# Scan, gather and end of a decoder layer rebuilt, and four of eighteen expert transfers a loop pass issued by ScalarE

**Profiler page.** How to read it: one execution, slowest core, us unless ns; L and a number is a source line. 1 busy time by engine, 2 the same in 40 slices (tenths; PEclk the granted TensorE clock), 3 DMA queues, 4 the chain that set the end, 5 groups by cost and what they waited for, 6 DMA issues and landing times.

```text
span 1486.0 us, 19617 instructions
## 1 busy us (share of the span) xinstructions
PE 1411.4 (95%) x7839; PEld 837.9 (56%) x7839; DVE 538.0 (36%) x934; ACT 367.2 (25%) x546; POOL 78.5 (5%) x132
## 2 busy tenths in 40 slices
PE   6999888699999899999999999999999999999996
PEld 6988878577889774444444444444444444444442
DVE  5666766666755441221222212122122221212212
ACT  5774565336445430100000000010000000001001
POOL 1110000000060000000000000000000000000000
PEclk9999989899999989999999999999999999999998
DMA  6433323335585478999999999999999999999994
GB/s 209 143 114 118 118 80 112 108 104 213 170 304 194 180 320 325 426 427 427 430 428 426 430 428 426 430 428 426 430 428 426 430 428 427 430 428 427 430 428 193
DMA packets 65451, 477.36 MB, mean 321 GB/s; under 512 B 5664, under 2 KB 6816, under 8 KB 40704
## 3 DMA queue, kind: packets, MB, share of 16 engines
q1 hardware_dynamic: 64560, 473.74, 78.1%
q0 software_dynamic: 848, 3.02, 0.6%
HBM read 475.68 MB, written 1.05 MB: 321 GB/s over the span
## 4 chain that ended last, share of the span: by engine, by line
PE 80%; DVE 2%; issue 2%; ACT 2%; DMA 1%; DVEq 0%; ACTq 0%
PE bank L806 30%; PE bank L816 15%; PE bank L493 15%; PE bank L830 9%; PE bank L878 5%; PE bank L858 1%; PE bank L840 1%; PE bank L606 1%; DMA raw<-in_w_gate 1%; DVE w_lo L1283 1%; ACT w_hi L934 0%; PE bank L849 0%; PE bank L679 0%; PE bank L867 0%; PE bank L657 0%
## 5 line engine op out<-in xcount | busy, mean ns | idle before, releaser
L806 PE MATMUL bank<-ring,xe 128*64 128x512 f32 x2048 | 448.6, 596 | 0.8 <-DVE xe L1771 0.8
L806 PEld LDWEIGHTS bank<-ring,xe 128*64 128x64 f32 x2048 | 144.6, 137 | 299.9 <-issue 298.9
L816 PE MATMUL bank<-ring,ae 128*64 128x512 f32 x1024 | 225.2, 592 | 0.0
L1283 DVE TENSOR_TENSOR w_lo<-raw,w_hi 128x2048 fp32r<-128x2048 f32 (+1 forms) x66 | 153.4, 2329 | 74.4 <-ACT w_hi L934 74.1
L1765 DVE TENSOR_TENSOR h<-bank,h 128x512 f32<-128x512 f32 x128 | 82.5, 686 | 255.6 <-PE bank L878 255.6
L493 PE MATMUL bank<-xta,w_hi 128*128 128x256 f32 x912 | 172.8, 290 | 0.4 <-issue 0.4
L1753 DVE TENSOR_SCALAR gg<-bank 128x512 f32<-128x512 f32 x32 | 22.1, 692 | 379.2 <-PE bank L806 379.2
L816 PEld LDWEIGHTS bank<-ring,ae 128*64 128x64 f32 x1024 | 73.4, 137 | 146.4 <-issue 145.8
L493 PEld LDWEIGHTS bank<-xta,w_hi 128*128 128x128 f32 x912 | 144.7, 194 | 3.1 <-issue 2.2
L830 PEld LDWEIGHTS bank<-sel,u 128*128 128x128 f32 x1024 | 127.4, 202 | 23.8 <-issue 22.7
L1224 ACT ACTIVATE gs<-gg 128x512 f32<-128x512 f32 x32 | 20.2, 630 | 462.3 <-DVE gg L1753 462.3
(11 more groups left out here) (288 smaller groups left out, 1298.0 us busy)
## 6 DMA issues: line engine op xcount, KB each, us to landing
ring<-in_w_gu SPq DMA_DIRECT2D x128, 2048.0 KB, 23.5
ring<-in_w_dn SPq DMA_DIRECT2D x64, 2048.0 KB, 22.6
raw<-in_w_in SPq DMA_DIRECT2D x24, 1024.0 KB, 5.1
raw<-in_w_ssm_o SPq DMA_DIRECT2D x8, 1024.0 KB, 5.0
raw<-in_w_gate SPq DMA_DIRECT2D x8, 1024.0 KB, 5.2
raw<-in_w_ckv SPq DMA_DIRECT2D x8, 1024.0 KB, 5.5
raw<-in_w_attn_o SPq DMA_DIRECT2D x4, 1024.0 KB, 5.1
raw<-in_w_out SPq DMA_DIRECT2D x4, 1024.0 KB, 5.2
```

What stands on the lines that cost most here:

```text
L806: res = mm(bank[b][SLOTS * n:SLOTS * n + SLOTS, :], xe[:, 2 * k + kk, :], w[:, at:at + TN], start=False, stop=k == GU_TILES - 1 and kk == ...
L816: res = mm(bank[2][SLOTS * n:SLOTS * n + SLOTS, :], ae[:, 4 * q + kk, :], ring[m % RING][:, cols], start=False, stop=q == DN_TILES - 1 and ...
L1283: V.tensor_tensor(w_lo[t % HL][:, :, 0:width], raw[t % RAW][:, :, 0:width], w_hi[t % HL][:, :, 0:width].bitcast(F32), ALU.subtract).then_i ...
```

**Old kernel.**

| what | before |
|---|---|
| time, median of 3 (lowest to highest) | 1488.81 us (1487.17 to 1489.86) |
| the profiled execution's own time, and its span | 1487.92 us, 1486.0 us |
| granted TensorE clock, mean | 0.977 |
| TensorE busy (PE) | 1411.4 us, 95% |
| VectorE (DVE), ScalarE (ACT), GpSimd (POOL) busy | 538.0, 367.2, 78.5 us |
| TensorE busy in 80 to 160, 160 to 240 and 240 to 320 us | 73.05, 70.86, 63.55 us of 80 each |
| TensorE busy in 900 to 1100 us | 199.32 us of 200 |
| DMA share in 900 to 1100 us | 1.01 |
| moved by DMA | 477.36 MB, mean 321 GB/s |

**Task.**

```python
# scan, per head (32 heads, 4 groups of 8, chunks of 128 tokens)
a_cum = jnp.cumsum(a, axis=-1)
seg = a_cum[..., :, None] - a_cum[..., None, :]
lmat = jnp.exp(jnp.where(causal, seg, -jnp.inf))
cb = jnp.einsum('bclgn,bcsgn->bgcls', cc, bc)
y_diag = jnp.einsum('bgcls,bgrcls,bcsgrp->bclgrp', cb, lmat, xdt)
...
y_off = jnp.einsum('bclgn,cbgrpn,bgrcl->bclgrp', cc, prev, jnp.exp(a_cum))
y = (y + xs * d_skip[:, None]).reshape(bsz, seq, D_INNER) * jax.nn.silu(z)
yf = yf * lax.rsqrt(jnp.mean(yf * yf, axis=-1, keepdims=True) + RMS_EPS)   # per group of 512
...
# experts: gate is zero for the experts that a token did not choose
for e in range(N_EXPERTS):
    gu = t @ w_gu[e] + b_gu[e]                      # w_gu[e] is 1024 x 2048
    g, up = jnp.split(gu, 2, axis=-1)
    g, up = jnp.minimum(g, 7.0), jnp.clip(up, -7.0, 7.0)
    act = (up + 1.0) * (g * jax.nn.sigmoid(1.702 * g))
    y = y + gate[:, e:e + 1] * (act @ w_dn[e] + b_dn[e])   # w_dn[e] is 1024 x 1024
return rmsnorm(h + y, final_norm_w)
```

**Change tried.** In the scan, TensorE makes the cumulated decays once, turned, GpSimd stores them to device memory, and loads them back spread over 128 partitions for 8 heads at a time; the differences and exponentials then work in place. The gate product moves from GpSimd to VectorE, the scaling of the attention's probabilities too, and the group norm's factor is applied per token behind the output product. The gather makes token rows first and turns them. ScalarE issues the refills of the two down slots in two of the three turns of a pass. The last expert tile comes in two halves, and the output norm goes by halves of the tokens. Its core:

```diff
-    out += [x(3)[1], x(3)[0]] + so(1) + so(2)
+    out += [x(3)[0]] + so(1) + [x(3)[1]] + so(2)
...
-        z = LAST_TILE["x", g] + 2
+        z = LAST_TILE["x", g] + 1
         put(z + 1, "xt", g)
         put(z + 2, "state", g)
-        for q in range(4):
-            put(z + 1 + q, "decays", g, q)
-            put(z + 2 + q, "y", g, q)
-        put(z + 6, "norm", g)
+        for c in range(NT):
+            put(z + c, "gaps", g, c)
+            put(z + 1 + c, "masked", g, c)
+            put(z + 2 + c, "y", g, c)
+        ready = max(z + 5, LAST_TILE["so", (g - 1, 1)]) if g else z + 5
+        put(ready, "yparts", g)
+        put(ready + 2, "norm", g)
...
+BY_SCALAR = [TILES * i + GU_TILES + GU_TILES + q for i in range(UNROLL - 1) for q in range(DN_TILES)]
...
+        cte = put("cte", [P, GH, P])
+        gm = [put(f"gm{c}", [P, GH, P]) for c in range(NT)]
+        acum_t = put("acum_t", [SH, NT, P])
+        scratch = nc.dram_tensor("decay_rows", (SG, NT, GH, P), F32, kind="Internal").ap()
...
-                    refill(u, j, experts)
+                    if j not in BY_SCALAR:
+                        refill(u, j, experts)
             experts = [expert_of(end * UNROLL + i) for i in range(2)]
-            for j in range(2 * TILES - RING):
+            for j in range(2 * TILES - RING - 1):
                 refill(end, j, experts)
+            j = 2 * TILES - RING - 1
+            wait_tiles(sp, end * (UNROLL * TILES) + (j + 1))
+            for part in range(2):
+                cols = slice(2 * D * part, 2 * D * part + 2 * D)
+                sp.dma_start(ring[j % RING][:, cols], w_dn[experts[1], DN_TILES - 1, :, cols]
+                             ).then_inc(S(f"last_half{part}_loaded"), 16)
...
-                       skip_group_check=True).then_inc(S("bank4_full"), 1)
+                       skip_group_check=True)
+                    for c in range(NT):
+                        res = mm(bank[4][0:SH, (c + 1) * P:(c + 2) * P], a_t[:, c, :], upto[:, :], start=False, stop=True,
+                                 skip_group_check=True)
+                    res.then_inc(S("bank4_full"), 1)
...
-                elif what == "decays":
-                    g, q = arg
-                    c, half = divmod(q, 2)
-                    use.claim(4)
-                    for i in range(4):
-                        head = GH * g + 4 * half + i
-                        res = mm(bank[4][:, i * P:(i + 1) * P], a_t[:, c, head:head + 1].to_broadcast([P, P]),
-                                 upto[:, :], start=i == 0, stop=True, skip_group_check=True)
-                    res.then_inc(S("bank4_full"), 1)
-                    use.next(4)
+                elif what in ("gaps", "masked", "yparts"):
+                    pass
...
-                    pe.wait_ge(S("ysq_made"), g + 1)
+                    pe.wait_ge(S("ysq_added"), g + 1)
                     use.claim(5)
-                    for m in range(TK):
-                        res = mm(bank[5][:, 0:T], ones[:, :], ysq[:, m, :], start=m == 0, stop=m == TK - 1)
+                    for c in range(NT):
+                        res = mm(bank[5][:, c:c + 1], ysq[:, 0, c * P:(c + 1) * P], ones[:, 0:1], start=c == 0, stop=True,
+                                 skip_group_check=True)
...
-                for k in range(KD):
-                    rows_of = slice(2 * P * (k // 2) + k % 2, 2 * P * (k // 2) + 2 * P, 2)
-                    for c in range(NT):
-                        res = mm(bank[4][:, k * SLOTS:(k + 1) * SLOTS], u2[:, c, rows_of], sel[:, c, :],
-                                 start=k == 0 and c == 0, stop=c == 1, skip_group_check=True)
+                for c in range(NT):
+                    for n in range(2):
+                        res = mm(bank[4][SLOTS * n:SLOTS * n + SLOTS, :], sel[:, c, :], u2[:, c, TN * n:TN * n + TN],
+                                 start=c == 0, stop=c == 1, skip_group_check=True)
                 res.then_inc(S("gathered"), 1)
+
+            def turn_rows(nth):
+
+                pe.wait_ge(S("xg_made"), nth)
+                for j in range(TK):
+                    first_col = 2 * P * (j // 2) + j % 2
+                    res = tr(bank[4][:, j * P:(j + 1) * P], xg[:, first_col:2 * P * (j // 2) + 2 * P:2], ident[:, :])
+                res.then_inc(S("rows_turned"), 1)
...
-            for q in range(DN_TILES):
+            for q in range(DN_TILES - 1):
                 down_tile(end, TILES + GU_TILES + q, q)
+            w = ring[(2 * TILES - 1) % RING]
+            for kk in range(4):
+                if kk % 2 == 0:
+                    pe.wait_ge(S(f"last_half{kk // 2}_loaded"), 16)
+                for n in range(2):
+                    cols = slice(D * kk + TN * n, D * kk + TN * n + TN)
+                    res = mm(bank[2][SLOTS * n:SLOTS * n + SLOTS, :], ae[:, 4 * (DN_TILES - 1) + kk, :], w[:, cols],
+                             start=False, stop=kk == 3, skip_group_check=True)
+            res.then_inc(S("moe_tiles"), 1)
+            pe.wait_ge(S("oex_made"), end * UNROLL + 2)
+            pe.wait_ge(S("back_made"), end * UNROLL + 2)
+            pe.wait_ge(S("up_clamped"), end * UNROLL + 2)
+            pe.wait_ge(S("tokens_added"), end * (2 * UNROLL) + 3)
             for c in range(NT):
-                combine(end * UNROLL + 2, c)
+                for n in range(2):
+                    r = slice(SLOTS * n, SLOTS * n + SLOTS)
+                    res = mm(bank[6 + n if c == 0 else n][:, :], back[r, c * P:(c + 1) * P], oex[r, :], start=True,
+                             stop=True)
+                res.then_inc(S("combined"), 1)
...
-                elif what == "decays":
-                    g, q = arg
-                    c = q // 2
-                    par = q % 2
+                elif what == "gaps":
+                    g, c = arg
                     if c == 1:
-                        use.full(4)
-                        if 4 * g + q > 2:
-                            act.wait_ge(S("cte_made"), 2 * g + q - 2)
-                        A_(ea[:, :, :], bank[4][:, :].rearrange("p (i l) -> p i l", i=4), ACT.Exp
-                           ).then_inc(S("ea_made"), 1)
-                    act.wait_ge(S("bank4_free"), use.n[4] + 1)
-                    A_(seg[par][:, :, :], seg[par][:, :, :], ACT.Exp).then_inc(S("lmat_made"), 1)
-                    use.next(4)
-                elif what == "y":
-                    g, q = arg
-                    if q == 3:
-                        act.wait_ge(S("yz_made"), g + 1)
+                        act.wait_ge(S("rows1_loaded"), 16 * (g + 1))
                         if g:
-                            act.wait_ge(S("yvar_made"), g)
-                        A_(ysq[:, :, :], yt[:, :, :], ACT.Square).then_inc(S("ysq_made"), 1)
-                elif what == "norm":
+                            act.wait_ge(S("y_made"), 2 * g)
+                        A_(cte[:, :, :], gm[1][:, :, :], ACT.Exp).then_inc(S("ea_made"), 1)
+                    act.wait_ge(S("gaps_made"), 2 * g + c + 1)
+                    A_(gm[c][:, :, :], gm[c][:, :, :], ACT.Exp).then_inc(S("lmat_made"), 1)
...
+            def move_rows(nth):
+
+                act.wait_ge(S("gathered"), nth)
+                A_(xg[:, :], bank[4][:, :], ACT.Copy).then_inc(S("xg_made"), 1)
...
+            def refill(i, expert):
+
+                for q in range(DN_TILES):
+                    slot = (TILES * i + 2 * GU_TILES + q) % RING
+                    act.dma_start(ring[slot][:, :], w_gu[expert, 1 + q, :, :]).then_inc(S(f"ring{slot}_loaded"), 16)
+
             with act.Fori(0, end) as u:
+                after_next = [act.snap(act.to_reg((u * UNROLL + (i + 3)) & (NE - 1)), min_val=0, max_val=NE - 1)
+                              for i in range(UNROLL - 1)]
                 for i in range(UNROLL):
-                    body(u * UNROLL + i, False)
+                    it = u * UNROLL + i
+                    silu_gate(it + 2)
+                    move_out(it * TILES + (2 * GU_TILES + DN_TILES))
+                    if i < UNROLL - 1:
+                        refill(i, after_next[i])
+                    move_acts(it + 2)
+                    move_rows(it + 3)
+                    move_back(it + 2, it * 2 + 2)
...
-            act.wait_ge(S("tokens_done"), 1)
+            A_(stat[:, 49:50], ident[:, 0:1], ACT.Sqrt)
             for c in range(NT):
-                squares = ring[c][:, 0:D]
-                res = A_(squares, h[:, c, :], ACT.Square, accum_out=stat[:, 52 + c:53 + c])
-            res.then_inc(S("out_ms"), 1)
-            act.wait_ge(S("out_var"), 1)
-            A_(stat[:, 54:56], stat[:, 54:56], ACT.Sqrt).then_inc(S("out_sd"), 1)
+                act.wait_ge(S("tokens_done"), c + 1)
+                A_(ring[c][:, 0:D], h[:, c, :], ACT.Square, accum_out=stat[:, 52 + c:53 + c]).then_inc(S("out_ms"), 1)
+                act.wait_ge(S("out_var"), c + 1)
```

(189 more changed lines are left out.)

73 lines of the change are left out of this document (26 added, 47 removed).

**Forecast.** The saturated transfers at 428 GB/s (29.4 us a turn) were taken to bound the expert stage, latency and TensorE together the stretch before. Sum: 1488.8 - 24 - 6 - 6 = 1452.8, said as 1453 us, range 1436 to 1472.

**After the run.** New time over old: 0.9707, so faster.

| what | before | after |
|---|---|---|
| time, median of 4 (lowest to highest) | 1487.99 us (1485.82 to 1489.86) | 1443.55 us (1441.88 to 1448.09) |
| ratio, 95% interval | | 0.9707 (0.968 to 0.9734) |
| the profiled execution's own time, and its span | 1487.92 us, 1486.0 us | 1448.09 us, 1446.0 us |
| granted TensorE clock, mean | 0.977 | 0.979 |
| PE busy | 1411.4 us | 1350.6 us |

The kernel became 44 us faster. The profiled execution was the slowest of the four, so the spans of the two traces differ by 40.0 us only; the medians of the four executions differ by 44.4.

A forecast was written before the change was run, and what follows sets the result against it.

The forecast's parts named there:

- TensorE's saving in a turn: Expert stage: the new gather cuts a turn to about 27.2 us, but transfers need 29.4, so 1.4 us a turn become waits.
- for which the prediction had 6: Expert stage's start: the first two gathers stand before the queue has a backlog, so faster ones gain about 6 us.
- 24 us for the scan: Scan: decay products, most norm sums and reciprocals go, new VectorE work and memory round trip take part back: 24 us.
- the decay products (21 us: Scan: decay products leave TensorE, 18.5 us for 112 of 128 records, so 21 us.
- the second queue at 0: Expert stage: ScalarE issuing two down slots on its own queue changes the order of landings, not the rate: 0.
- 6 us for the halved last tile: Kernel's end: half a tile, serial second combine, 1.28 us table load and overlap of token halves give about 6 us.

**Why the prediction was right, and where it was not.**

**What set the time.** The main cause of the measured 44 us is that the expert stage starts 40 us earlier, because the dense stage is shorter. In that stage 403 MB of expert weights come at a steady 428 GB/s, before and after. Before, TensorE's turns of 28.6 us used up its lead over the transfers just at the end: it waited for a tile once, 0.6 us at 1455 us, and was done with the last tile 6 us behind the last transfer. So a faster TensorE had little to win in this stage, and the stage's earlier start brought nearly all. With the dense stage's changes alone the kernel took 1447.8 us against 1487.1, so 39.3 us are theirs.

**The transfers, and the gather's saving.** The prediction said that TensorE's saving in a turn, 1.4 us or 40 us in all, would become waits for tiles. It did. The turn of TensorE fell from 28.6 to 27.16 us as foreseen, held from 563 to 736 us while tiles were ahead, and then the turns took 29.4 us by the transfers. With the new gather alone the kernel gained 8.0 us (interval 5.8 to 11.2, from the ratio 0.9925 to 0.9961), for which the prediction had 6. The Trainium skill, page "DMA: Bandwidth & Descriptors", section "Where 436 GB/s comes from", puts the ceiling of the core's SBUF ports at 435 GB/s. The 428 GB/s of this trace stay 1.6% below it, with the DMA engines busy throughout (share 1.01). The same section lets a limit of about 358 GB/s bind transfers between HBM and SBUF; this trace does not agree, as the weights came from HBM at 428, and the measurement decides.

**The scan was undersized.** The prediction counted 24 us for the scan, and it was 39.3. It had the decay products (21 us, in the trace 20.7), most of the norm sums and the reciprocals, and took something off for new work. The stretches up to the block of 144 dense products, before and then after (length, PE, PEld, DVE, ACT and POOL busy, PE clock, DMA share, GB/s):

```profile
0.00:377.60 377.60, 329.65 (x2267) 291.82 (x2267) 245.30 (x419) 212.50 (x304) 31.06 (x51) 0.95 0.39 130
0.00:337.80 337.80, 301.49 (x2126) 270.68 (x2126) 243.53 (x456) 208.14 (x291) 15.49 (x43) 0.96 0.47 158
```

TensorE's busy time fell by 28.2 us and its idle time by 11.6 us, 39.8 in all. So the term of 24 us was too small in two ways. Work alone gave 4 us more, and idle time had no term, although the prediction had noted that TensorE was busy only 64 to 73 of each 80 us there. Three waits of TensorE shrank: ahead of the products with the scan's output (14.9 to 3.5 us), ahead of the decay products (7.3 us, gone) and behind the norm's reciprocal ahead of the state products (5.8 us, gone). One grew, for the masked decays (0.6 to 11.7 us). The longest of those that went, in the chain of the kernel before:

```profile
277.73 1.73 PE bank L638 x8
279.45 10.49 issue
289.94 7.87 PE bank L493 x24
```

"issue" hides who was waited for. The timeline of the kernel before does show it:

```profile
281.15 0.42 DVE L1469 TENSOR_SCALAR rs<-bank 128x256 f32<-128x256 f32 x1
281.64 1.28 ACT L1046 ACT_TABLE_LOAD   x1 [2.74 <-DVE rs L1469]
282.94 0.42 ACT L1046 ACTIVATE rs<-rs 128x256 f32<-128x256 f32 x1
283.38 1.75 DVE L1472 RECIPROCAL rs<-rs 128x256 f32<-128x256 f32 x1 [1.82 <-ACT rs L1046]
285.17 1.22 DVE L1475 TENSOR_TENSOR yt<-yt,rs 128x1024 f32<-128x1024 f32 x1
286.43 1.70 ACT L1052 ACTIVATE xts<-yt,vecs 128x256 fp32r<-128x256 f32 x4 [3.08 <-DVE yt L1475]
...
288.17 1.67 DVE L1481 SCALAR_TENSOR_TENSOR xts<-yt,vecs,xts 128x256 fp32r<-128x256 f32 x4 [1.77 <-ACT xts L1052]
```

The output product of the last group stood behind its sum of squares, root, reciprocal and scaling, one after another on two engines. In the changed kernel the factor is applied to the product's result, so the product needs none of them. The groups of these products up to the dense block, before and after:

```profile
L493 PE MATMUL bank<-w_hi,xts 128*128 128x512 f32 x128 | 45.5, 440 | 14.9 <-issue 11.4 <-DVE conv L1678 2.0 <-DVE att L1713 1.1
L506 PE MATMUL bank<-w_hi,xts 128*128 128x512 f32 x128 | 42.3, 413 | 3.5 <-DVE conv L1751 3.3 <-DVE att L1788 0.2
```

VectorE had no part in the gain by its load: 245.3 us busy before, 243.5 after in those stretches. The differences of the decays now take VectorE 4.8 us less (18.0 to 13.2), and the probabilities' scaling, new there, takes 8.1 us. With the decay products put back beside the new way, 11 to 14 us were lost, and not their 21. How the other 25 to 28 us of the scan divide between the norm's chain, the norm sums (7.6 to 2.7 us), the clock and the order of blocks was not taken apart by a run, so that the norm's chain is a large part of them is argued from the trace and not shown.

**ScalarE's queue was not free.** The prediction put the second queue at 0, since the order of landings would change and not the rate. The rate indeed stayed at 428 GB/s, but the order has a price: with every transfer issued by SyncE the kernel took 1437.0 us against 1444.4, 7.4 us less. The transfers are over at nearly the same time (1417.8 and 1419.5 us in the traces); what differs is what TensorE still has to do then. ScalarE's tiles land 18 us after issue and the down tiles of SyncE 36, so TensorE stands waiting for a down tile while tiles of a later turn lie ready. At the last such wait, tiles that ScalarE had issued at 1365 us were there at about 1384, and the down tile, issued at 1350, came at 1390.6. When the stream ends, this work is still ahead of it: nine tiles after its last wait instead of three, and it needs 13 to 15 us behind the last landing (two traces) instead of 6. In the middle of the run nothing is lost, since the transfers are never idle: with ScalarE kept out of the last of ten passes alone, the kernel took 1437.4 us. The Trainium skill, page "DMA: Bandwidth & Descriptors", section "Queues, rings and completion order", says that a DMA engine goes round between the queues that have work, packet by packet. By that rule a short queue overtakes a long one, and the landings of 18 against 36 us agree.

**The end of the kernel.** The prediction had 6 us for the halved last tile, the joined combining product, the table load and the norm by halves. From the end of the last tile to the end of the span it took 15.4 us before (1470.6 to 1486.0) and 11.4 after (1434.6 to 1446.0), 4 us less. The table load was still on the way of ScalarE, but beside the combining product. The half tile bought nothing that can be seen, as TensorE was late for the last tile in any case. No run changed the end alone. If the gains of scan and gather add up, 2.8 us are left for it: 1487.1 less 39.3 and 8.0 is 1439.8, and with the new end the kernel without ScalarE's queue took 1437.0.

**The sum.** Foreseen were 24 + 6 + 6 + 0 = 36 us. Measured were 39.3 for the scan, 8.0 for the gather, 2.8 for the end and 7.4 lost by ScalarE's queue. That these make up the 42.8 us of the runs made together (44.4 in the first measurement) proves nothing by itself, as the 2.8 us are what was left over. The forecast of 1453 us was 9 us high. It came that near by luck: 15 us too few for the scan and 2 too few for the gather stood against 7 us of the queue's cost that it left out and 3 too many for the end.

**What to carry to other kernels.**

Where a stage's transfers run at a constant rate with a share of 1 and the time from issue to landing grows, the engine that looks busy is living on its buffers: price a saving by when the stream starts and by what is left to do when it ends, not by the engine's busy time. A second issuing queue lets its few transfers overtake the long queue; here that was free in the middle of a saturated stream and cost 7 us at its end, so let the last pass be issued in the order of use. When a stage alternates engines, count the idle time that a removed link of the chain releases as well as its work, and move a per-token factor behind the product it would delay.

**What was not expected of the hardware.**

TensorE's clock fell to the lower of its two levels behind a short wait, and the products behind the wait took nearly twice as long. Busy time by stretch of the kernel after, around the scan's last products:

```profile
250.00:255.00 5.00, 5.00 (x44) 5.00 (x43) 3.98 (x9) 4.45 (x4) 0.00 (x0) 1.00 0.00 0
255.40:259.40 4.00, 0.26 (x3) 0.05 (x1) 4.00 (x3) 1.08 (x2) 0.00 (x0) 0.77 0.19 39
259.50:263.20 3.70, 3.63 (x32) 3.34 (x32) 3.61 (x7) 0.88 (x1) 0.00 (x0) 0.50 0.60 230
```

The engine was busy throughout to 255 us at 1.00 (2.4 GHz), rested 3.9 us for VectorE, and then worked at 0.50 (1.2 GHz). Eight of the products then took 0.85 us (260.48 to 261.33), where earlier in the same trace, at 1.00 and with no such wait ahead of them, eight took 0.44 us (156.74 to 157.18). Over the whole scan those products took 23.8 us (14.4 and 9.4) in the kernel after, against 19.0 us (12.3 and 6.7) before and 18.2 us (11.4 and 6.8) with the decay products back in the gap. So about 5 us of what the removed work saved came back behind the gap that it left.

This is no loss on balance. The kernel before had the same fall elsewhere: behind the 10.5 us in which TensorE stood for the norm's chain, its granted clock was 0.50 from 289.94 to 294.00 us. The products with the scan's output took 72.8 us before and 68.2 after, 4.6 us less, and the mean clock up to the dense block was 0.95 before and 0.96 after.
